# Second layer's state-space tables moved into the first layer's feed-forward stage, with no fence between the layers

## The edit

The second layer's tables are written as generators, and their pieces are called between units of the first feed-forward stage: the angles on VectorE behind units 4 and 6, BX behind 7 to 14, CM behind 19 to 23, TM behind 26 and 27; GpSimd's phases behind 9 to 18; TensorE's lag products and transposes around 25 to 32. Units 37 and 38 hold the squares and sums of block 0 of the next layer, and its norm stands behind unit 37. The fence behind the first feed-forward stage is gone; waits on semaphores take its place. In block 0 of the second layer the state work begins between the query units. Some tables move to other memory. The first layer's own tables stay as they were.

```diff
 def ffn_items(l):
             for j in range(4):
                 yield ("up", x, j)
+                if l < L - 1 and x in NEXT_SUMS:          # NEXT_SUMS = (37, 38)
+                    yield ("ss", 4 * (x - NEXT_SUMS[0]) + j, 0)
...
 # PE, block and ffn
+                    if b == 0 and l > 0 and x in (1, 4):
+                        ssm_x(b, x // 4)
...
+                            if l < L - 1 and x in NEXT_SUMS:
+                                square_sums(4 * (x - NEXT_SUMS[0]) + j, subs_of(0), sum_banks(0))
...
+                    if l < L - 1 and x in (25, 26):
+                        lag_table(l + 1, x - 25)
+                    if l < L - 1 and 29 <= x < 33:
+                        for k in range(2 * (x - 29), 2 * (x - 29) + 2):
+                            turn_bx(l + 1, k // 4, k % 4)
...
             for l in range(L):
-                for piece in range(8):
-                    square_sums(piece, subs_of(0), sum_banks(0))
+                if l == 0:
+                    for piece in range(8):
+                        square_sums(piece, subs_of(0), sum_banks(0))
...
                 ffn(l)
-                if l < L - 1:
-                    fence(pe, n)
...
 # ACT, ffn
+                    if l < L - 1:
+                        if x == 3:
+                            tables_first(l + 1)
+                        if x == 6:
+                            tables_trig(l + 1)
+                        if 30 <= x < 34:
+                            for k in range(2 * (x - 30), 2 * (x - 30) + 2):
+                                tables_bm(k // 4, k % 4)
+                        if x == NEXT_SUMS[1]:
+                            rs(NUM[l + 1, 0, "ss", 7, 0], subs_of(0), sum_banks(0))
...
 # DVE, block and ffn
+                elif b == 0:
+                    for x in range(len(units)):
+                        qk_norm(l, b, x)
+                        if x >= 2:
+                            step(l, b, 0, (2, 2, 3)[x - 2])
...
+                def next_tables(l, x):
+                    if x == 4:
+                        work["angles"] = tables_angles(l)
+                        next(work["angles"])
+                    if x == 6:
+                        next(work["angles"])
+                    if x == 7:
+                        work["b"] = tables_b(l)
+                    if 7 <= x < 15:
+                        next(work["b"])
+                    if x == 19:
+                        work["c"] = tables_c(l)
+                    if 19 <= x < 23:
+                        next(work["c"])
+                        next(work["c"])
+                    if x == 23:
+                        next(work["c"])
+                    if x == 26:
+                        work["t"] = tables_t(l)
+                    if x in (26, 27):
+                        next(work["t"])
+                    if x == 34:
+                        w.wait_ge(bx_turned, 8 * (l + 1))
+                        tables_magt()
...
+                    if l < L - 1:
+                        next_tables(l + 1, x)
+                        if x == NEXT_SUMS[0]:
+                            w.wait_ge(acc_done, 8 * 36)
+                            norm(lambda k: XNS[0][:, k, 0:512], 0, P_G1 + 8 * (l + 1))
...
 # POOL, ffn
+                    if l < L - 1 and x == 9:
+                        turned = phases(l + 1)
+                    if l < L - 1 and 9 <= x < 19:
+                        next(turned)
```

More of the change, by code:

```diff
@@ L1 @@
+import itertools
 import math
@@ L102, in chunk_of, with mixing_items @@
     return {"k": "kv", "v": "kv", "vs": "kv", "glu": "glu"}.get(kind)
-def mixing_items():
+def mixing_items(l):
     def tiles(b, kind, idx):
@@ L112, in mixing_items @@
     for b in (0, 1):
-        for piece in range(8):
-            yield (b, "ss", piece, 0)
+        if b == 1 or l == 0:
+            for piece in range(8):
+                yield (b, "ss", piece, 0)
         if b == 0:
@@ L144, in mixing_items, with ffn_items @@
     yield from tiles(3, "out", range(8))
-def ffn_items():
+NEXT_SUMS = (37, 38)
+def ffn_items(l):
     yield ("n2", 0, 0)
@@ L172, in use @@
             last[mine[key]] = count
-        for b, kind, i, si in mixing_items():
+        for b, kind, i, si in mixing_items(l):
             count += 1
@@ L182, in make_plan @@
                 use((b, "cv"), ("cache", l, 1, "cv", 1, 2048))
-        for kind, x, j in ffn_items():
+        for kind, x, j in ffn_items(l):
+            if kind == "ss":
+                count += 1
+                num[l + 1, 0, "ss", x, 0] = count
+                continue
             for piece in range(8 if kind == "n2" else 1):
@@ L326, in build_program @@
         sc2.close()
-        sc2, TB = scope("t_", dict(BX=([128, 2, 16, 128], F32), Bi=([128, 2, 512], F32), Ci=([128, 2, 512], F32)))
+        sc2, TB = scope("t_", dict(BX0=([128, 16, 128], F32), BX1=([128, 16, 128], F32), Bi=([128, 2, 512], F32), Ci=([128, 2, 512], F32)))
         sc2.close()
@@ L332, in build_program @@
             XN2=([128, 8, 1600], BF16), H0=([128, 4, 512], BF16), H1=([128, 4, 512], BF16), R0=([128, 512], BF16),
-            R1=([128, 512], BF16)))
+            R1=([128, 512], BF16), BX0=([128, 16, 128], F32), Bi=([128, 2, 512], F32)))
         sc.close()
@@ L361, in build_program @@
         PHs32 = xn_flat[1][:, 0:4096].bitcast(F32).rearrange("p (s j) -> p s j", s=16)
-        PQ = UP[:, :, :].rearrange("p s j -> p (s j)")[:, 0:2048].bitcast(F32).rearrange("p (t s j) -> p t s j", t=2, s=16)
         r2_flat = R2[:, :, :].rearrange("p a b -> p (a b)")
-        TQ1, TQ2 = r2_flat[:, 0:1024].bitcast(F32), r2_flat[:, 1024:2048].bitcast(F32)
+        up_flat = UP[:, :, :].rearrange("p s j -> p (s j)").bitcast(F32)
+        h_flat = H[:, :, :, :].rearrange("p a s j -> p (a s j)").bitcast(F32)
+        bm_flat = BM[:, :, :, :].rearrange("p a s j -> p (a s j)").bitcast(F32)
+        PQ = [f[:, 0:1024].rearrange("p (t s j) -> p t s j", t=2, s=16) for f in (up_flat, h_flat)]
+        TQ1 = [r2_flat[:, 0:1024].bitcast(F32), bm_flat[:, 0:512]]
+        TQ2 = [r2_flat[:, 1024:2048].bitcast(F32), bm_flat[:, 512:1024]]
+        CI_IN = [TB["Ci"], bm_flat[:, 1024:2048].rearrange("p (c n) -> p c n", c=2)]
+        BI_IN = [TB["Bi"], B["Bi"]]
+        BXS = [[TB["BX0"], TB["BX1"]], [B["BX0"], MAGT]]
         def u_home(b):
@@ L493, in keep, with table_inputs @@
                     sp.dma_start(out=wab[0][:, A_OFF[name]:A_OFF[name] + 2048], in_=WR[li % RING][:, :]).then_inc(wab_out[li % RING], 16)
+            def table_inputs(l):
+                sp.dma_start(out=BI_IN[l][:, :, :], in_=tab_b[l].rearrange("p (c n) -> p c n", c=2)).then_inc(tabx_in, 16)
+                sp.dma_start(out=CI_IN[l][:, :, :], in_=tab_c[l].rearrange("p (c n) -> p c n", c=2)).then_inc(tabx_in, 16)
             def turn_u(b):
@@ L509, in sp_program @@
             for l in range(L):
[L510 to L513, removed]
                 if l == 0:
+                    table_inputs(0)
                     for b in range(1, 4):
@@ L520, in sp_program @@
                     keep(("u0", "u1", "kv", "q0", "q1"))
-                w.wait_ge(ph_step, tab_mark["ph", l])
+                if l == 0:
+                    w.wait_ge(ph_step, tab_mark["ph", l])
                 turn_u(0)
@@ L561, in sp_program @@
                 fence(sp, n)
+                if l < L - 1:
+                    sp.dma_start(out=TS[:, 0:3, :], in_=tab_p[l + 1].rearrange("p (a s) -> p a s", a=3)).then_inc(tab_in, 16)
+                    table_inputs(l + 1)
                 sp.dma_start(out=kso[l], in_=cache_k[l][:, 4:128, :]).then_inc(shift_out, 16)
                 sp.dma_start(out=vso[l], in_=cache_v[l][:, 4:128, :]).then_inc(shift_out, 16)
-                if l < L - 1:
-                    fence(sp, n)
             for s, (blk, o, wd) in enumerate(FSUBS):
@@ L612, in square_sums, with turn_bx, lag_table @@
                         occ[bank] = (rs_ln, n.up("rs_ln"))
-            def tables(l):
-                BX, Ci = TB["BX"], TB["Ci"]
+            def turn_bx(l, c, gi):
                 w.wait_ge(tab_step, tab_mark["BX", l])
[L617 to L624, removed]
+                bank = 7 - (4 * c + gi) % 2
+                claim(bank)
+                for i in range(4):
+                    tr = pe.transpose(out=PSUM[:, bank, i * 128:(i + 1) * 128], in_=BXS[l][c][:, 4 * gi + i, :], identity=ident[:, :])
+                tr.then_inc(bx_turned, 1)
+                occ[bank] = (bm_out, n.up("bm"))
+            def lag_table(l, part):
                 w.wait_ge(tab_step, tab_mark["nCi", l])
-                claim(7)
-                for s in range(16):
+                if part == 0:
+                    claim(7)
+                for s in range(8 * part, 8 * part + 8):
                     for c in range(2):
-                        mm = pe.matmul(PSUM[:, 7, 32 * s:32 * s + 32], lhsT=BX[:, c, s, :], rhs=Ci[:, c, 32 * s:32 * s + 32],
```

(125 more changed lines are left out.)

## The computation

```python
z = rmsnorm(x, norm1_g) @ w_in            # q | k | v | u | gates
q, k = rmsnorm(q), rmsnorm(k)             # per head of 64
attn = sliding_window_attention(q, k, v)  # 128 back, ALiBi, sinks

step = exp(log_step)                      # S5 branch: 32 groups, 64 complex states
mag = exp(lam_re * step)
ar, ai = mag * cos(lam_im * step), mag * sin(lam_im * step)
cr = ((ar - 1) * lam_re + ai * lam_im) / den
ci = (ai * lam_re - (ar - 1) * lam_im) / den
bb = (cr + i ci) * (b_re + i b_im)        # input table, from weights alone
h[t] = a * h[t-1] + bb @ u[t]
y = Re(c @ h) + d_skip * u
ssm = glu(gelu(y))

x = x + (sig(g_a) * (attn @ w_attn_o) + sig(g_s) * (ssm @ w_ssm_o)) @ w_out
x = x + relu(rmsnorm(x, norm2_g) @ w_up) ** 2 @ w_down
```

## Baseline

| | |
|---|---|
| times of the kernel before | 2330.49, 2458.53, 2461.18 us |
| profiled execution: its time, its span | 2332.82 us, 2331.5 us |
| PE busy | 1868.5 us (80%) |
| DVE busy | 1215.3 us (52%) |
| ACT busy | 695.9 us (30%) |
| POOL busy | 695.4 us (30%) |
| chain that ended last | PE 62%, DVE 17%, ACT 6%, issue 6% |
| granted TensorE clock, mean of cores | 0.904 to 0.913 |

### Profiler output for the unedited kernel

One profiled execution on the slowest core, in us unless ns is written; L12 is line 12 of the kernel. 1 busy time (PEld: TensorE's weight loads), 2 busy tenths in 40 slices (PEclk: granted clock), 3 DMA queues, 4 the chain that ended last, 5 costly groups with the idle time before them and its releaser, 6 DMA issues.

```text
span 2331.5 us, 33925 instructions; the slowest of 8 cores (2304.8 to 2331.5 us)
## 1 busy us (share of the span) xinstructions
PE 1868.5 (80%) x10878; PEld 1025.2 (44%) x10878; DVE 1215.3 (52%) x2249; ACT 695.9 (30%) x1185; POOL 695.4 (30%) x959
## 2 busy tenths in 40 slices
PE   0357788888667999999943588887877589999998
PEld 0143343445433555555522434343555245555554
DVE  2957575755433444444476667574663244444444
ACT  1234444443222111111132336352522411111111
POOL 2601313140311333333353031313104113333332
PEclk9769899998878999999966599999988789999999
DMA  8425733342240255452111043334324202222224
GB/s 209 135 54 107 183 107 111 109 115 85 70 99 1 38 85 87 83 82 46 37 55 55 1 118 109 109 109 110 99 82 96 54 12 42 39 37 37 37 37 149
DMA packets 82890, 188.19 MB, mean 81 GB/s; under 512 B 32544, under 2 KB 35360, under 8 KB 82528
## 3 DMA queue, kind: packets, MB, share of 16 engines
q0 software_dynamic: 43568, 143.85, 27.3%
q1 hardware_dynamic: 39152, 42.18, 5.7%
HBM read 214.96 MB, written 36.73 MB: 108 GB/s over the span
## 4 chain that ended last, share of the span: by engine, by line
PE 62%; DVE 17%; ACT 6%; issue 6%; DMA 3%; SPq 3%; POOLq 1%; POOL 1%; DVEq 0%; ACTq 0%
PE PS L597 56%; DVE a_R L1244 4%; SPq L544 2%; DVE XN L1247 1%; DMA a_UY<-a_UP 1%; DVE b_XN L1247 1%; POOLq L462 1%; DMA ident<-c_ident 1%; ACT SQ L973 1%; PE PS L607 1%; PE PS L702 1%; DVE a_Ma L1244 1%; PE PS L629 1%; DVE t_BX L1244 1%; DVE a_Xc L1431 1%
## 5 line engine op out<-in xcount | busy, mean ns | idle before, releaser
L1244 DVE TENSOR_TENSOR X<-X,PS 128x512 f32<-128x512 f32 (+2 forms) x720 | 426.2, 594 | 535.3 <-PE PS L597 526.2
L597 PE MATMUL PS<-XN,wr 128*128 128x512 bf16 (+2 forms) x2512 | 526.8, 366 | 147.8 <-DVE a_KT L1247 68.3
L597 PE MATMUL PS<-b_H,wr 128*128 128x512 bf16 (+1 forms) x2560 | 483.2, 348 | 20.2 <-DVE X L1244 19.9
L1858 POOL TENSOR_TENSOR b_H<-b_R 128x512 bf16<-128x512 bf16 (+1 forms) x320 | 284.4, 889 | 660.6 <-ACT b_R L1198 660.5
L597 PEld LDWEIGHTS PS<-XN,wr 128*128 128x128 bf16 x2512 | 252.0, 102 | 383.7 <-issue 181.8
L1198 ACT ACTIVATE b_R<-PS 128x512 bf16<-128x512 f32 (+1 forms) x320 | 167.2, 523 | 787.3 <-PE PS L597 779.4
L597 PE MATMUL PS<-b_XN,wr 128*128 128x288 bf16 (+1 forms) x2048 | 359.8, 334 | 14.4 <-DVE b_XN L1247 14.4
L597 PEld LDWEIGHTS PS<-b_H,wr 128*128 128x128 bf16 x2560 | 249.4, 99 | 240.5 <-issue 39.6
L597 PEld LDWEIGHTS PS<-b_XN,wr 128*128 128x128 bf16 x2048 | 201.0, 98 | 166.2 <-issue 19.0
L1750 POOL DMA_DIRECT2D wr<-wab x154 | 82.4, 537 | 544.9 <-PE PS L597 465.3
L597 PE MATMUL PS<-a_GA,wr 128*128 128x512 bf16 (+2 forms) x640 | 133.9, 363 | 4.0 <-POOL a_GA L1838 4.0
(11 more groups left out here) (181 smaller groups left out, 1906.2 us busy)
## 6 DMA issues: line engine op xcount, KB each, us to landing
wr<-wab POOLq DMA_DIRECT2D x154, 512.0 KB, 4.2
wr<-wf POOLq DMA_DIRECT2D x64, 512.0 KB, 6.7
wr<-wa POOLq DMA_DIRECT2D x22, 512.0 KB, 10.2
wab<-wr SPq DMA_DIRECT2D x22, 512.0 KB, 9.4
wab<-wa POOLq DMA_DIRECT2D x22, 512.0 KB, 5.3
yt<-X SPq DMA_DIRECT2D x3, 2048.0 KB, 8.1
X<-xt SPq DMA_DIRECT2D x2, 2048.0 KB, 19.9
X<-xt SPq DMA_DIRECT2D x1, 2304.0 KB, 30.3
```

The source lines that it names most:

```text
L597: mm = pe.matmul(out, lhsT=lh, rhs=rh, start=(i == 0), stop=(i == m))
L1244: return dve.tensor_tensor(out=out, in0=a, in1=b, op=o)
L1858: pool.tensor_tensor(out=B["H%d" % (x % 2)][:, j, 0:wd], in0=R[:, 0:wd], in1=R[:, 0:wd], op=ALU.mult).then_inc(hf_done, 1)
```

## Expected

The prediction took TensorE to bound the feed-forward stage and to be nearly idle between the layers. 99 us from the gap and 5 us behind it, less 25 us, gave 2330.5 - 79 = 2251 us, range 2228 to 2280.

## Timing with the edit

New time over old: 0.974, so faster.

The ratio of the times, after to before, is 0.974, with a 95% interval of 0.9712 to 0.9769: about 60 us of 2328 (0.026 x 2328). The profiled execution took 2271.48 us, and two others 2267.23 and 2267.50 us. A fourth took 2373.34 us, and is left out of the ratio as are the longer times of the kernel before.

What follows compares the result with a forecast made beforehand.

Steps and rivals of the forecast that it cites:

- The gap: Between the layers, 124 us with TensorE nearly idle: 23 to 26 us would stay, so about 99 us go.
- Better clock and earlier state work behind the gap: Second layer's state work starts between the query units and at a better clock, which may give another 5 us.
- What the stage pays: First feed-forward stage: the moved work and the stalls and slowing it brings there were to cost 25 us.
- a stall at the angles: Feed-forward stage: the angles' second part, some 13 us on VectorE against a 7 us wait, stalls about 5 us.
- the lag products: Feed-forward stage: TensorE takes them over, 12.5 us at half clock, so 6 us.
- the transposes, the sums: Feed-forward stage: TensorE takes them over, about 2 us.
- the norm: Feed-forward stage: standing ahead of the last additions, it costs about 3 us.
- GpSimd slowing VectorE's additions: Feed-forward stage: GpSimd's phase pieces of up to 9 us run beside VectorE's additions and slow them, estimated 7 us.
- the 7 us that was read from a unit of full width: Feed-forward stage: VectorE was taken to wait about 7 us in each unit, as room for the angles' second part.

## Looking back

### Why the direction was right and the gain too high

**What made the kernel faster.** The 125.5 us between the first feed-forward stage and the second layer's first score product, in which TensorE was mostly idle, became 28.0 us (means of the cores): 97.5 us went. With the next block's sums and norm put back behind the stage, and the tables left in it, the gap was 45.0 us. So 80.5 us of the 97.5 are the tables' and the rest of the reordering's, and 17.0 the sums' and the norm's. The feed-forward stage gave back 37.3 us, from 498.1 to 535.4. That is 60.2 us net, and the time moved by 60 us (ratio 0.974). That the two agree so closely is in part luck: the stretches ahead of the stage and behind the gap were together 8.7 us longer in the changed kernel's profile, so its mean core gained 51.5 us, and the time goes by the slowest core. The missing fence has no part in it that can be measured: with the fence alone put back the ratio was 0.9744 and the gap 28.8 us. How the 80.5 us divide between the tables and the state work's earlier start was not tried.

**The gap: right.** 23 to 26 us were forecast to stay in it, and so about 99 us to go. It was 28.0 and 97.5.

**Better clock and earlier state work behind the gap, 5 us: not seen.** From the first scores on, the mean went from 1019.8 to 1024.1 us. In six profiled kernels it was anywhere from 1012.9 to 1024.1, so nothing of the size of 5 us can be read from it. The granted clock in the 40 us from the first scores on was 0.60 before and 0.62 after, so the busier stretch ahead did not bring a better one.

**What the stage pays, 25 us: too low by 12, and this is the step that failed.** The forecast had 5 us for a stall at the angles, 6 for the lag products, 2 for the transposes, 2 for the sums, 3 for the norm and 7 for GpSimd slowing VectorE's additions. The measured costs are how much later each unit starts than in the kernel before, in the mean of the cores:

- The angles, forecast at 5 us, cost 11.3. Their second part, a chain of 48 small operations on VectorE in one piece, was rightly taken for 13 to 14 us, but the room beside it was not the 7 us that was read from a unit of full width. A piece behind unit 6 runs against the up products of unit 8, a narrow stretch of 288 positions, and these take 4.08 us. TensorE waited 9.64 us and then ran 20 products in 5.89 us, where 20 of the same width took 4.48 us elsewhere in the stage. With the piece cut in four and spread over units 6 to 10, with the following pieces moved back, the wait was 0.16 us, the stage 12.0 us shorter and the ratio 0.9694.
- CM, the output table, and TM, the lag table, stood at nothing in the forecast. CM cost 4.6 us: two of its pieces, of six VectorE operations each, ran against narrow units, with waits of 1.12 and 2.00 us, and behind the second the granted clock was 0.66 over 4.5 us. TM's copies on VectorE, beside another narrow unit, brought a wait of 1.36 us.
- The lag products, forecast at 6 us, cost 8.0. The 6 was the old 12.51 us halved, but 32 of the 64 took 3.88 us and the other 32 took 3.65 us, the latter at a granted clock of 1.00.
- The transposes, forecast at 2 us, cost 3.7. A set of 8 took 1.04 us. In the old gap three of the four sets had taken 1.11 us and one 1.04, and the granted clock over them was 1.00 already, so there was nothing to halve. In the old gap (window, length, PE, PEld, DVE, ACT, POOL with counts, granted clock, DMA share, GB/s):

```profile
1270.80:1278.00 7.20, 4.58 (x36) 3.47 (x33) 1.16 (x2) 5.79 (x12) 1.56 (x3) 1.00 0.62 218
```

- The sums and the norm, forecast at 2 and 3 us, cost 7.3, measured by putting them back behind the stage: the norm of 7 us held back the additions, TensorE waited 2.92 us, and the 52 products behind that wait took 7.81 us, against 6.53 for the same ones on the slowest core of the kernel without tables.
- GpSimd's phases against VectorE's additions, forecast at 7 us, cost nothing that can be measured. The 13 units with the phases took 149.85 us from down product to down product, and 149.70 before. The additions stayed at 0.69 us beside GpSimd's work.

So two errors of the forecast pulled apart: 19 us too little for the rest, 7 too much for the phases. That the sum of the costs missed by only 12 us is in part luck. With the tables left out altogether the stage was 504.7 us, which puts all of the table work at 30.7 us.

### What to carry to other kernels

Work moved beside the engine that sets the pace is free only piece by piece: each piece has to fit the wait of the engine that takes it in the very unit where it lands, and not the wait of a typical unit. Look up the width of the unit that runs beside it (here two units later), cut long chains of small dependent operations first, and keep long pieces away from the narrow units. Before a time is halved for a better clock, read the clock that it ran at. The fence, at which all engines came together anyway, cost TensorE 1.1 us here; what stood behind it in a serial chain was the cost.

### What the runs showed of the hardware

VectorE's additions with one operand in PSUM were not slowed by GpSimd, while table pieces with both operands in SBUF were. VectorE and GpSimd of the changed kernel, first a product without GpSimd's phases beside it, then a unit with both:

```profile
857.82 0.68 DVE L1300 TENSOR_TENSOR BM<-b_BX,TS 128x512 f32<-128x512 f32 x1
...
914.94 2.23 DVE L1300 TENSOR_TENSOR BM<-b_BX,TS 128x512 f32<-128x512 f32 x1
915.55 1.06 POOL L1889 TENSOR_TENSOR H<-CM 128x512 f32<-128x512 f32 x1
...
922.62 1.29 POOL L1889 TENSOR_TENSOR XN<-H 128x512 f32<-128x512 f32 x1
923.34 0.69 DVE L1300 TENSOR_TENSOR X<-X,PS 128x512 f32<-128x512 f32 x1 [0.17 <-PE PS L621]
```

The table product took 2.23 us beside GpSimd's operations on tables, where one of the same form at 857.82 us, with no such operation beside it, took 0.68 us; the addition took 0.69 us, nearly all of it beside a GpSimd operation. The table pieces were slowed in time that VectorE had to spare, and the stage lost nothing there (11.9 us late at unit 8 and at unit 22). The Trainium skill, "SBUF — State Buffer", section "SBUF: two separate sides", says that VectorE and GpSimd share a pair of ports as an exclusive lock, and that an operation of VectorE with two SBUF inputs contends for it, though only against a GpSimd operation that reads SBUF. By that rule an addition that reads X from SBUF and the other operand from PSUM goes free, and the trace agrees.

A short wait of TensorE can cost more than its own length: behind the 2.92 us wait the granted clock over the next 7.9 us was 0.83, and 52 products took 1.28 us longer than on the slowest core of the kernel without tables, where the same wait of 2.92 us had no such sequel. In the changed kernel all eight cores had it (7.81 to 7.89 us for these products), in the kernel without tables two of eight (8.00 and 8.01 us). Why the clock fell in some and not in others the runs do not settle.
